# An encoder trunk on one core: each attention block's value products moved one block earlier, and two subtractions moved from VectorE to GpSimd

## The edit

In iteration b TensorE now does the values of block b-1 behind that block's transposes, and one iteration at the end falls away. The fillers are placed anew: in the fourth block of a group they stand ahead of the transposes, and in the last group six of them are spread over three blocks and six stand in the last iteration. ScalarE and VectorE take the output of block b-2 instead of b-3, at a later place of the iteration. In each group but the last, the second query tile's `aq_lo` and the next weight slot's `w_lo` are made by GpSimd instead of VectorE.

```diff
--- before.py
+++ after.py
@@ -536,6 +536,13 @@
             a_sink_column(0)
             a_sink_column(1)
 
+            def a_w_lo(c):
+
+                pool.wait_ge(w_ready, c)
+                pool.wait_ge(w_hi_ready, c + 1)
+                pool.tensor_tensor(w_lo[c % 2][:, 0:W_COLS], w_raw[c % 2][:, 0:W_COLS], f(w_hi[c % 2][:, 0:W_COLS]),
+                                   ALU.subtract).then_inc(w_ready, 1)
+
             def a_q_lo(m):
 
                 pool.wait_ge(q_hi_ready, m + 1)
@@ -561,9 +568,14 @@
                 if b == 0:
                     w_split_hi(C_Q // 2, 0, W_COLS)
                     w_split_hi(C_Q // 2, 1, W_COLS)
-                if g < GROUPS - 1 and (n == 3 if g == 0 else n == 2):
-                    a_q_lo(2 * g + 2)
-                    w_split_hi(C_Q // 2 + g + 1, 0, W_COLS)
+                if g < GROUPS - 1:
+                    c = C_Q + 2 * g
+                    if n == 3 if g == 0 else n == 2:
+                        a_q_lo(2 * g + 2)
+                        w_split_hi(c // 2 + 1, 0, W_COLS)
+                    if n == 3:
+                        a_q_lo(2 * g + 3)
+                        a_w_lo(c + 2)
                 if g and n == 0:
                     w_split_hi(C_Q // 2 + g, 1, W_COLS)
 
@@ -773,12 +785,12 @@
             for b in range(1, A_BLOCKS):
                 g, n = divmod(b, NT)
                 nk = a_keys(b - 1)[1]
-                if b >= 3:
-                    a_o_hi(b - 3)
                 if g < GROUPS - 1 and (n == 3 if g == 0 else n == 2):
                     a_q_hi(2 * g + 2)
                 a_exp(b, 0)
                 a_exp(b, 1)
+                if b >= 2:
+                    a_o_hi(b - 2)
                 a_pt_hi(b - 1, 0)
                 if n == 0:
                     a_pt_hi(b - 1, 1)
@@ -790,10 +802,9 @@
                     a_pt_hi(b - 1, 2)
                 if g < GROUPS - 1 and n == 3:
                     a_q_hi(2 * g + 3)
-            a_o_hi(A_BLOCKS - 3)
             a_pt_hi(A_BLOCKS - 1, 0)
+            a_o_hi(A_BLOCKS - 2)
             a_pt_hi(A_BLOCKS - 1, 1)
-            a_o_hi(A_BLOCKS - 2)
             a_o_hi(A_BLOCKS - 1)
             act.wait_ge(small_in, 5 * 16)
 
@@ -1201,11 +1212,12 @@
                 if g < GROUPS - 1:
                     return [(a_q_step, 2 * g + 2 + n // 2, k) for k in range(4 * (n % 2), 4 * (n % 2 + 1))]
                 if b < A_BLOCKS:
-                    return [(a_wo_step, 0, k) for k in ((0, 1), (2,), (3,), (4, 5))[n]]
-                return [(a_wo_step, 1, k) for k in range(3 * (b - A_BLOCKS), 3 * (b - A_BLOCKS + 1))]
-
-            for b in range(1, A_BLOCKS + 2):
+                    return [(a_wo_step, 0, k) for k in ((0, 1), (2, 3), (4, 5), ())[n]]
+                return [(a_wo_step, 1, k) for k in range(6)]
+
+            for b in range(1, A_BLOCKS + 1):
                 n = b % NT
+                nk = a_keys(b - 1)[1]
                 steps = a_filler(b)
 
                 def fill(count):
@@ -1213,30 +1225,27 @@
                         step(m, k)
                     del steps[:count]
 
-                def turn(i):
-                    if b <= A_BLOCKS and i < a_keys(b - 1)[1]:
-                        a_turn(b - 1, i)
-
-                def values(i):
-                    if b >= 2 and i < a_keys(b - 2)[1]:
-                        a_values(b - 2, i)
-
                 if b < A_BLOCKS:
                     a_scores(b, 0)
                     if n:
                         a_scores(b, 1)
-                if n == 3 or b == A_BLOCKS:
-                    fill(len(steps) - 1)
-                turn(0)
-                values(0)
-                turn(1)
+                if b == A_BLOCKS:
+                    fill(3)
+                elif n == 3:
+                    fill(KD)
+                a_turn(b - 1, 0)
+                a_turn(b - 1, 1)
                 if n == 0 and b < A_BLOCKS:
                     a_scores(b, 1)
-                fill(len(steps) // 2 if n < 3 else 1)
-                values(1)
-                turn(2)
-                values(2)
-                fill(len(steps))
+                fill(2 if b < A_BLOCKS else 1)
+                a_values(b - 1, 0)
+                if nk > 2:
+                    a_turn(b - 1, 2)
+                fill(1)
+                a_values(b - 1, 1)
+                fill(KD)
+                if nk > 2:
+                    a_values(b - 1, 2)
 
             def wo_phase(c0, u0, o_count):
 
@@ -1675,8 +1684,7 @@
             def a_q_lo(m):
 
                 dve.wait_ge(q_hi_ready, m + 1)
-                g = m // 2 % 2
-                dve.tensor_tensor(aq_lo[:, g, m % 2, :], q_tmp[:, m % 2, :], f(aq_hi[:, g, m % 2, :]), ALU.subtract) \
+                dve.tensor_tensor(aq_lo[:, 0, m, :], q_tmp[:, m, :], f(aq_hi[:, 0, m, :]), ALU.subtract) \
                     .then_inc(q_ready, 1)
 
             av_lo_v, av_hi_v = (x[:, :, HD:].rearrange("p t (g z d) -> p t g z d", g=GROUPS, z=2)[:, :, :, 0, :]
@@ -1739,8 +1747,6 @@
             for b in range(1, A_BLOCKS):
                 g, n = divmod(b, NT)
                 nk = a_keys(b - 1)[1]
-                if b >= 3:
-                    a_o_lo(b - 3)
                 if g < GROUPS - 1 and (n == 3 if g == 0 else n == 2):
                     a_q_out(2 * g + 2)
                 a_max(b, 0)
@@ -1749,27 +1755,27 @@
                     a_max(b, 2)
                     a_max(b, 3)
                     a_invert(b, 0)
+                    if b >= 2:
+                        a_o_lo(b - 2)
                     a_pt_lo(b - 1, 0)
                     a_pt_lo(b - 1, 1)
                 else:
+                    a_o_lo(b - 2)
                     a_pt_lo(b - 1, 0)
                     a_invert(b, 0)
                     a_pt_lo(b - 1, 1)
                     a_max(b, 2)
                     a_max(b, 3)
                 a_invert(b, 1)
+                if g < GROUPS - 1 and n == 3:
+                    a_q_out(2 * g + 3)
                 if nk > 2:
                     a_pt_lo(b - 1, 2)
-                if g < GROUPS - 1 and n == 3:
-                    a_q_out(2 * g + 3)
-                    w_split_lo(C_Q // 2 + g + 1, 0, W_COLS)
-                    a_q_lo(2 * g + 3)
                 if g and n == 1:
                     w_split_lo(C_Q // 2 + g, 1, W_COLS)
-            a_o_lo(A_BLOCKS - 3)
             a_pt_lo(A_BLOCKS - 1, 0)
+            a_o_lo(A_BLOCKS - 2)
             a_pt_lo(A_BLOCKS - 1, 1)
-            a_o_lo(A_BLOCKS - 2)
             a_o_lo(A_BLOCKS - 1)
             dve.wait_ge(small_in, 5 * 16)
 
```

## The program it belongs to

```python
def _windowed_gqa(h, pos, w_qkv, sink, w_o):          # 16 heads in 4 groups, head size 64, blocks of 128 queries
    qkv = h @ w_qkv
    q, k, v = jnp.split(qkv, [1024, 1280], axis=-1)
    ...                                               # each query block sees its own, the last and the next key block
    scores = jnp.einsum('bnqkgd,bnskd->bnkgqs', q, kb)
    scores = scores - slopes * dist
    scores = jnp.where(mask, scores, NEG)
    p = jax.nn.softmax(jnp.concatenate([scores, sink_col], axis=-1), axis=-1)[..., :-1]
    out = jnp.einsum('bnkgqs,bnskd->bnqkgd', p, vb)
    return out.reshape(B, S, 1024) @ w_o

for i in range(2):
    h = h + mix(_rmsnorm(h, norm_mix[i]))
    h = h + _swiglu(_rmsnorm(h, norm_ffn[i]), ffn_w_gu[i], ffn_w_down[i])
return _rmsnorm(h, final_norm)
```

## Baseline

| | |
|---|---|
| median of 3 runs | 1258.58 us (1256.86 to 1259.24) |
| the profiled execution | 1256.86 us, span 1255.0 us, mean granted clock 0.982 |
| TensorE matmul busy | 1191.0 us (95% of the span) |
| TensorE weight load busy | 986.1 us (79%) |
| VectorE busy | 621.6 us (50%) |
| ScalarE busy | 347.3 us (28%) |
| GpSimd busy | 404.6 us (32%) |
| chain that ended last | PE 83%, DVE 7%, issue 4%, ACT 3%, POOL 2% |

### Its profile

The page is one execution under the profiler, slowest core; times in us unless marked ns, Lnnn a source line. Parts: engine busy times, 40 slices in busy tenths (PEclk is TensorE's granted clock), DMA queues, the critical chain, the costliest instruction groups (busy, mean ns, idle before and its releaser), DMA issues.

```text
span 1255.0 us, 18169 instructions
## 1 busy us (share of the span) xinstructions
PE 1191.0 (95%) x5796; PEld 986.1 (79%) x5796; DVE 621.6 (50%) x1018; ACT 347.3 (28%) x680; POOL 404.6 (32%) x426
## 2 busy tenths in 40 slices
PE   6989999999999999999889899899999999999996
PEld 5867778788888888888867777678788888888885
DVE  7656665433433534454576766745433432343332
ACT  5245552222200111111365665632222200111101
POOL 2433435333321332343241422325333311333342
PEclk8989999999999999999979999999999999999998
DMA  6301103323432333432200001013233332333421
GB/s 177 93 26 35 34 18 101 100 84 100 118 94 75 100 100 90 118 93 89 71 12 25 28 8 33 18 34 118 84 100 94 109 103 80 101 88 96 117 84 67
DMA packets 176794, 97.71 MB, mean 78 GB/s; under 512 B 8816, under 2 KB 173168, under 8 KB 176752
## 3 DMA queue, kind: packets, MB, share of 16 engines
q1 hardware_dynamic: 176752, 97.17, 26.5%
HBM read 94.01 MB, written 2.10 MB: 77 GB/s over the span
## 4 chain that ended last, share of the span: by engine, by line
PE 83%; DVE 7%; issue 4%; ACT 3%; POOL 2%; DMA 1%; ACTq 0%; POOLq 0%; DVEq 0%; SPq 0%
PE bank L992 26%; PE bank L994 25%; PE bank L993 25%; PE bank L1461 2%; DVE w_lo L1543 1%; PE bank L1141 1%; POOL w_hi L479 1%; PE bank L1125 1%; DVE stat L2051 1%; DVE bpt_lo L2056 1%; DMA x_n<-in_x 1%; ACT s_a L745 0%; ACT s_b L923 0%; DVE w_lo L1560 0%; ACT bpt_hi L929 0%
## 5 line engine op out<-in xcount | busy, mean ns | idle before, releaser
L1543 DVE TENSOR_TENSOR w_lo<-w_raw,w_hi 128x1024 fp32r<-128x1024 f32 (+2 forms) x150 | 202.0, 1347 | 289.7 <-POOL w_hi L479 289.6
L479 POOL TENSOR_SCALAR w_hi<-w_raw 128x1024 fp32r<-128x1024 f32 (+3 forms) x158 | 182.5, 1155 | 426.4 <-PE bank L994 415.3
L992 PE MATMUL bank<-x_hi,w_lo 128*128 128x512 f32 x768 | 303.9, 396 | 10.2 <-DVE w_lo L1543 6.9
L993 PE MATMUL bank<-x_lo,w_hi 128*128 128x512 f32 x768 | 301.0, 392 | 0.0
L994 PE MATMUL bank<-x_hi,w_hi 128*128 128x512 f32 x768 | 300.8, 392 | 0.0
L992 PEld LDWEIGHTS bank<-x_hi,w_lo 128*128 128x128 f32 x768 | 145.2, 189 | 43.1 <-issue 5.1
L994 PEld LDWEIGHTS bank<-x_hi,w_hi 128*128 128x128 f32 x768 | 145.3, 189 | 30.5
L993 PEld LDWEIGHTS bank<-x_lo,w_hi 128*128 128x128 f32 x768 | 145.4, 189 | 29.0
L992 PE MATMUL bank<-f_hi,w_lo 128*128 128x512 f32 x352 | 137.9, 392 | 1.1 <-DVE f_lo L1823 1.1
L994 PE MATMUL bank<-f_hi,w_hi 128*128 128x512 f32 x352 | 137.2, 390 | 0.0
L993 PE MATMUL bank<-f_lo,w_hi 128*128 128x512 f32 x352 | 137.2, 390 | 0.0
(11 more groups left out here) (225 smaller groups left out, 1917.3 us busy)
## 6 DMA issues: line engine op xcount, KB each, us to landing
w_raw<-in_ffn_w_gu SPq DMA_DIRECT2D x88, 512.0 KB, 3.8
w_raw<-in_ffn_w_down SPq DMA_DIRECT2D x32, 704.0 KB, 4.5
w_raw<-in_a_w_qkv SPq DMA_DIRECT2D x10, 512.0 KB, 5.0
w_raw<-in_a_w_o SPq DMA_DIRECT2D x8, 512.0 KB, 3.6
w_raw<-in_b_w_o SPq DMA_DIRECT2D x8, 512.0 KB, 3.7
w_raw<-in_b_w_in SPq DMA_DIRECT2D x4, 672.0 KB, 4.1
w_raw<-in_b_w_uq SPq DMA_DIRECT2D x4, 576.0 KB, 4.0
x_n<-in_x SPq DMA_DIRECT2D x4, 512.0 KB, 5.1
```

The costliest lines, as they stand in the source:

```text
L479: pool.tensor_scalar(split_part(w_hi, s, cols, kv), raw_part(s, cols, kv), 1.0, 1.0, ALU.mult, ALU.mult) \
L992: pe.matmul(o, ll, rh, start=start, stop=False)
L993: pe.matmul(o, lh, rl, start=False, stop=False)
L1543: dve.tensor_tensor(split_part(w_lo, s, cols, kv), raw_part(s, cols, kv), f(split_part(w_hi, s, cols, kv)), ALU.subtract) \
```

## Measured

The kernel now needs 0.55% more time.

With the change the kernel takes 1263.85 us in the median (1259.43 to 1266.73, 16 runs) beside 1256.72 us before (1252.91 to 1259.24, 16 runs). The ratio is 1.0055, 95% interval [1.0042, 1.0069]: about 7 us slower. The profiled execution took 1259.48 us, span 1257.7 us.

What follows compares the result with a forecast made beforehand. The prediction took TensorE to bound the attention stage. It set 10 to 12 us of new waits against 5 to 8 us given back at the boundaries, took about +3 us, and predicted 1261.5 us, between 1252.5 and 1270.

Steps and rivals of the forecast that it cites:

- slower as the likeliest case: Whole kernel: chance 0.52 of slower, against 0.2 of no change and 0.28 of faster.
- What bounds the stage: Attention blocks, about 56 to 186 us: TensorE sets the end, busy 117.1 of 130 us; about 19 us winnable.
- The group boundaries give back 5 to 8 us: Three group boundaries: w_lo (1.3 us) and aq_lo (0.7 us) leave VectorE, giving back 5 to 8 us, waits and clock together.
- New waits of GpSimd of about 1 us at each boundary: Group boundaries: new waits of about 1 us each for GpSimd, needing 1.3 us for aq_lo, estimated 2.5 us for w_lo.
- Copy and subtraction are bare where no filler covers them: Between a block's transposes and values: copy (0.59 us) and subtraction (0.69 us), mostly covered by two filler steps, about 1.4 us.
- 10 to 12 us of new waits: Attention blocks: total of new waits, from 0.5 us with fillers, about 2 us four times, 1 to 1.5 us in three.
- a little more: First attention blocks: an unsized small addition to the new waits between transposes and values.
- What each wait costs: Blocks' new waits: bare wait 0.5 us with such fillers, about 2 us in the fourth block of each group.
- The sum: Whole kernel: 10 to 12 us of new waits against 5 to 8 us given back, taken as about +3 us.

## Review

### Why the prediction was right in direction and too small

The main cause of the loss: in the changed order TensorE waits for the remainder of a block's own transposed probabilities, 16 times, 14.6 us in all. With the reordering alone the kernel took 1.0065 [1.0043, 1.0088] of the time before; with the move to GpSimd alone 0.9987 [0.9966, 1.0008]. The full change measured 1.0055 [1.0042, 1.0069], 1263.85 us; the forecast was 1261.5 us, 1252.5 to 1270, slower as the likeliest case.

Where the 7.6 us of the attention stage (129.2 to 136.8 us) come from, in the two profiled executions: TensorE's idle time rose by 6.8 us. The waits for the remainder of the transposed probabilities (`apt_lo`) rose by 14.3 us (0.3 to 14.6) and those for GpSimd's `aq_lo` and `w_lo` by 1.4 us; those for the remainder of a block's output (`ot_lo`) fell by 6.2 us and those for the normalised probabilities by 2.5 us. TensorE's busy time rose by 0.7 us though slow stretches of its clock fell from 6.8 to 3.4 us, so an estimated 4 us (0.7 + 3.4) went into draining and refilling the matmul pipeline around the additional waits.

- *What bounds the stage.* The forecast said that TensorE sets the end there and that about 19 us of waits and half clock could be won at most. TensorE does set it: the stage's 7.6 us are its own idle and busy time, near the 7.1 us between the medians.
- *The group boundaries give back 5 to 8 us, by taking the subtractions that make `w_lo` and `aq_lo` off VectorE.* The cause was wrong, and this step failed. With the move to GpSimd alone, the waits for `ot_lo` still cost 4.0 us (7.1 us before) and those for GpSimd's `w_lo` 1.9 us, and no gain could be told in the time; with the reordering alone, the waits for `ot_lo` cost 0.9 us. It is the new order that frees the boundary: measured from the scores of block 7, the fourth of its group, VectorE begins the next query tile after 6.7 us instead of 8.0 us, and the output is taken two blocks behind instead of three. Which of the two weighs more was not tried. The size was too small for the two traces: at the boundaries 6.8 us of waits for `ot_lo` and 5.1 us of slow clock went and 1.4 us of waits for GpSimd came. The clock's part of that differs from execution to execution.
- *New waits of GpSimd of about 1 us at each boundary.* They were 2.0 us at the first (0.42 + 1.61), where the kernel before had 1.4 us already, and 0.4 us at the two others.
- *Copy and subtraction are bare where no filler covers them.* This was the right mechanism. With two of the fillers put between transposes and values in the fourth block of three groups, and nothing else changed, the first wait in it vanished and each of those blocks became 1.2 us shorter. The other waits were not taken apart in this way.
- *10 to 12 us of new waits.* This total was added up too low, while its items were near. They were 0.5 us in each block with two fillers behind the transposes (eight of them), 2 us in each of four fourth blocks, and 1 to 1.5 us in three more blocks of the last group: 15 to 16.5 us, not 10 to 12. Measured, in the same order: 5.9 us (five blocks at 0.66 us, two without a wait, and the first block at 2.61 us), 6.9 us (0.97 + 0.71 us three times, and 1.86 us) and 1.8 us, together 14.6 us. The two blocks without a wait have half of the next block's scores, and TensorE's wait for GpSimd's `w_lo`, in the gap beside the fillers. For the first block the forecast had only "a little more"; there VectorE made two `w_lo` (from 54.67 us on) and the four maxima of the next block before it began the subtraction, at 60.31 us.
- *What each wait costs.* The forecast priced a wait at its idle time. In effect it is more, since a block with 1.68 us of named waits and as many matmuls (56) became 2.21 us longer (7.31 to 9.52 us).
- *The sum.* Its terms, 10 to 12 us less 5 to 8 us, give 2 to 7 us; the text took +3 us, and the forecast lies 4.8 us above the median before; 7.1 us were measured. In the traces both sides were larger: 18.4 us of new cost (14.3 us of waits and an estimated 4.1 us around them) against 10.7 us given back (6.2 us for `ot_lo`, 2.5 us for the normalised probabilities, 3.4 us of clock, less 1.4 us for GpSimd). That the forecast time came near is in part luck, as two terms that were too small lie on opposite sides.

### What to carry to other kernels

Before an order that delays a product by one stage is shortened, count for every iteration the independent matmuls between the producer's last instruction and the consumer's first, since an iteration that has none shows the whole latency of the engines in between: here 1.86 us, beside 0.66 us with two fillers. Put fillers behind the producer, not ahead of it: in three blocks that was worth 1.2 us each. When waits are priced, take the length of the same piece of work with and without the wait: here each cost about a quarter of a microsecond more than the idle time that the trace names. And add the items of a forecast up once more before the total is used.

### What the runs showed of the hardware

The clock's slow stretches are not a fixed property of a kernel. Up to the fourth block the kernel before and the one with the move to GpSimd alone issue the same instructions with the same waits. Between the first filler and the scores of block 3, the first took 13.75 us and the second 12.19 us:

```profile
58.68:72.43 13.75, 12.02 (x60) 9.53 (x60) 9.19 (x27) 7.92 (x22) 4.86 (x10) 0.88 0.27 77
```

```profile
58.73:70.92 12.19, 10.46 (x60) 8.13 (x61) 9.21 (x27) 7.84 (x22) 4.87 (x10) 1.00 0.30 87
```

The same 60 matmuls ran at a mean clock of 0.88 in one and 1.00 in the other, behind the same wait of 1.57 us: in one execution the clock fell to its lower level of 1.2 GHz for part of it (0.50 from 66 to 68 us), in the other it stayed at 2.4 GHz. The Trainium skill ("TensorE: Matmul & The Clock Gate", What's actually happening) describes a clock with two levels and a point of change that varies between runs of one kernel; the two rows agree, here for a fall. This fall cost 1.6 us, as much as several of the waits, so a stage taken from one trace is compared after its slow stretches are told. With them taken off, the attention stage is 122.4 us before, 122.3 us with the move alone, 133.6 us with the reordering alone, 133.4 us with both and 130.3 us with both and the two fillers moved: at full clock, an estimate, the reordering costs 11 us.

The repeated runs bear this out. Of 21 runs of the kernel before, those at a mean clock of 0.979 took 1258.6 to 1258.9 us and those at 0.986 took 1250.9 to 1253.1 us. The mean over the runs is 0.983 for the kernel before and 0.986 for the one after (20 runs, from another set of executions, in which the kernel before was 2.3 us slower). Span times clock, an estimate of the span at full clock, is in the mean 1231.6 us before, 1231.1 us with the move alone, 1241.8 us with the reordering alone, 1244.0 us with both and 1240.0 us with both and the two fillers moved. So the reordering costs some 10 to 12 us at full clock; the repeated runs show 7 us because the clock stands higher in the new order, which gives some of it back.
